# Head pairs of a hybrid decoder layer: unrolled TensorE loop, an earlier first projection, gate eighths between value transposes, one weight rounded later

## The chip, the cores and the metric

The kernel runs on one core of one Trainium2 chip. The metric is the device time of one execution in microseconds (us). TensorE, VectorE, ScalarE, GpSimd and SyncE stand in the profile as PE, DVE, ACT, POOL and SP; PEld is TensorE's loading of weights, and a q behind an engine's name (SPq, POOLq) marks what its sequencer does, among it the issue of a DMA.

## The reference

One step of a decoder layer over 512 prompt rows and 8 sample rows, all in float32. What matters here is the part between the input projection and the output:

```python
xn = rmsnorm(x, norm1_g)
q, k, v, glu, gates = split(xn @ w_in)          # 3 groups x 8 heads x 64 for each of q, k, v
q, k = rmsnorm(q), rmsnorm(k)                    # per head
for g in range(3):                               # window, dilation: (128,1) (512,4) (2048,16)
    out[g], lse[g] = dilated_attention(q[g], k[g], v[g])
a = combine(out, lse) @ w_attn_out
u = glu_a * sigmoid(glu_b)
c = silu(layernorm(causal_dwconv(u, width=31))) @ w_conv_out
g_a, g_c = split(gates)
h = x + (sigmoid(g_a) * a + sigmoid(g_c) * c) @ w_o
y = h + relu(rmsnorm(h) @ w_ff1)**2 @ w_ff2
```

The outputs are y for both row groups, the keys and values, and the updated caches of the sample rows, which are copied from DRAM to DRAM.

## The kernel before

Every projection is made of units. A unit is one 1024 x 128 block of a weight: SP loads it into one of two buffers `w_raw` (`load`, L460), ScalarE rounds it to `w_high` (`cast`, L1011), VectorE makes the rest `w_low` (`split`, L1286), and TensorE multiplies it in 48 matmuls (`unit`, L690): eight slices of 128 rows, three products (high by high, high by low, low by high), two halves of 260 columns. A load waits for the split of the unit two before it, a cast for the matmuls of the unit two before it. One eighth of a unit is six matmuls.

The layer is worked in stages: 16 units of the GLU in a loop, then four head pairs (this change), then 8 units of the second gate (`U_CGATE`), the convolution's output, the attention's output, `w_o` and the two halves of the channel mixer. The head pairs are a loop over `tt` with two pairs `t2` written out in it, on TensorE, ScalarE, VectorE and SP alike; GpSimd has all four written out. A pair has 11 units: nine projections `project(i)` (three groups of q, of k and of v, two heads of 64 columns each) and two blocks of the first gate (`gate_parts`, cut in eighths that fill TensorE's gaps).

PSUM has eight banks. Banks 0 to 5 make three double banks, `pair(0)` to `pair(2)`, which the projections use in turn. In the attention of a pair banks 0 and 1 hold the scores, 2 and 3 the outputs, and 4 and 5 the gate. Banks 6 and 7 alternate for transposes and sums of squares; `tb_free` counts how often ScalarE has freed one of them.

The order within a pair on TensorE: the projections with the sums of the squares in between (`sums`, L579), the transposes of three key blocks, `score(0)`, the transposes of three value blocks (`kv_transposes`, L586) and of the new rows (`new_transposes`, L592), four gate eighths, and then for each quarter s of the queries: `turn(s)` (transposes of the probabilities, L617), `score(s + 1)` (L604, L608), gate eighths, `attend(s)` (L630), gate eighths. ScalarE copies the transposed blocks out in the same order, makes `exponent(0)` behind the last of these copies, copies the transposed probabilities, and at the end of the pair copies the outputs to `attn` (L998) and `far_b` (L999; both count `o_norm`) and the second gate block (`gate_copy(1)`, which first casts the weight of the next pair's second projection). VectorE normalises q and k, runs the taps of the convolution, takes the minimum for the exponentials (`maximum`, L1254), and ends the pair with `dots` (L1270, L1273), the products of cached keys and new queries. Between its two `dots` stands the split of the next pair's second projection. The queries for `dots` go through DRAM: GpSimd stores the new rows when ScalarE has copied them, waits, and loads them back into `q01` and `q2` (L1618 to L1622). Behind that it stores the gate and the sums of the exponentials, and adds two channel tiles to `c_sum`, for which the first matmuls behind `U_CGATE`'s first unit wait (L750).

Of the kernel before, what the change touches and what calls it, by code (L numbers as in the profile page):

```python
# [85 lines left out]
U_QKV = U_GLU + 16  # L86
PER_T = 9 + 2
# [8 lines left out]
SQ_TREE = ((0, 1, 2, 0), (2, 3, 4, 0), (0, 2, 0, 2), (4, 5, 6, 0), (6, 7, 8, 0), (4, 6, 0, 5), (0, 4, 0, 6))  # L96


GATE_FIRST = 4
GATE_PARTS = ((2, 2), (2, 1), (2, 1), (1, 1))  # L100
TB_PER_T = 30
TAP_SLOTS = (3, 3, 3, 4, 4, 4, 5, 5, 3, 3, 3, 3, 3)
# [13 lines left out]
def build_step(nc, x_prompt, x_sample, cache_k1, cache_v1, cache_k2, cache_v2, cache_k3, cache_v3,  # L116
# [13 lines left out]
    with ctx:  # L130
# [221 lines left out]
        v_done = sem("v_done")  # L352
# [184 lines left out]
        def qkv_pair(pe, unit, tt, t2):  # L537
# [11 lines left out]
                return 6 + n % 2  # L549

            def project(i):
                if i < 2:
                    pe.wait_ge(o_norm, cnt(2, 2))
                elif i == 2:
                    pe.wait_ge(gate_copied, cnt(2, 2))
                else:
                    pe.wait_ge(norm_done, cnt(6, i - 2))
                unit(U_QKV + PER_T * t2 + i, 2 * PER_T, tt, pair(i % 3), x_high, x_low).then_inc(unit_done, 1)
# [87 lines left out]
            pe.wait_ge(v_done, cnt(3, 2))  # L646
            score(0)
            kv_transposes(v_feat[:, 0, :])
            kv_transposes(v_feat[:, 1, :])
            new_transposes(qk[:, 0:G, :])  # L650
            pe.wait_ge(v_done, cnt(3, 3))
            kv_transposes(v_feat[:, 2, :])
            new_transposes(qk[:, G:2 * G, :])
            new_transposes(v_feat[:, :, :])
            gate_parts(GATE_FIRST)
            pe.wait_ge(tb_free, cnt(TB_PER_T, 19 + 2))
            for s in range(NB):
                turn(s)
# [13 lines left out]
        def _(pe):  # L672
# [57 lines left out]
            pe.wait_ge(head_ones_done, 1)  # L730


            with pe.Fori(0, 2) as tt:
                for t2 in range(2):
                    qkv_pair(pe, unit, tt, t2)
            pe.wait_ge(o_norm, 2 + 8)

            def tile(n, b, it):

                pe.wait_ge(tile_free, at_(n + 1, b, it))  # L740
                return pair(n % 2)


            for j in range(8):
                unit(U_CGATE + j, 0, 0, tile(j, 0, 0), x_high, x_low).then_inc(unit_done, 1)
                if j == 0:
                    pe.wait_ge(c_summed, 1 + KT)
                    for h in range(2):
                        for odd in range(2):
                            mm = pe.matmul(ps[:, 4 + h, 0:HT], ones[:, :], c_sum[:, odd, h * HT:(h + 1) * HT], start=odd == 0, stop=odd == 1)  # L750
                    mm.then_inc(mean_done, 1)
                if j == 1:
                    pe.wait_ge(tb_free, 2 + 4 * TB_PER_T)
                    for k in range(KT):
                        mm = pe.transpose(ps[0:CW - 1 + TS, 6 + k // 4, (k % 4) * P:(k % 4 + 1) * P],
                                          u_in[:, k, TP:UW], ident[:, :])
                    mm.then_inc(ut_done, 1)
                if j == 3:
                    pe.wait_ge(csq_sum, KT - 1)
                    pe.wait_ge(ut_copied, 1)  # L760
                    for h in range(2):
                        mm = pe.matmul(ps[:, 6 + h, 0:HT], ones[:, :], ln_sq[:, 0, h * HT:(h + 1) * HT], start=True, stop=True)
                    mm.then_inc(var_done, 1)
                if j == 2:
                    pe.wait_ge(s_red, 2 * NB)
                    pe.wait_ge(centred, KT)
                    at = 0
                    for g in range(G):
                        n = SROWS[g]
                        mm = pe.transpose(ps[0:64, 4, at:at + n], s_score[0:n, g, :], ident[0:n, 0:n])  # L770
                        at += n
                    mm.then_inc(s_tr, 1)
                if j == 5:
                    pe.wait_ge(s_pn, 1)
                    at = 0
                    for g in range(G):
                        n = SROWS[g]
                        mm = pe.transpose(ps[0:n, 5, g * 64:(g + 1) * 64], s_prob[:, at:at + n], ident[0:64, 0:64])
                        at += n
                    mm.then_inc(s_ptr, 1)  # L780
# [130 lines left out]
        def act_pair(act, cast, done, tt, t2):  # L911
# [26 lines left out]
            for i in range(9):  # L938
                if i == 8:
# [1 line left out]
                    act.wait_ge(rows_free, cnt(1, 1))  # L941
                    copy_bank(k_tok[:, :, 0, :], P, 512, True).then_inc(tb_free, 1)
                    copy_bank(k_tok[:, :, 1, :], P, 512, True).then_inc(tb_free, 1)
                next_cast(i)
                done(U_QKV + PER_T * t2 + i, 2 * PER_T, tt)
                if i < 6:
                    act.activation(halves(square[:, i % 2, :]), pair(i % 3), ACT.Square).then_inc(sq_done, 1)
# [35 lines left out]
                act.activation(halves(gate_stage[:, f, :]), pair(2), ACT.Copy).then_inc(gate_copied, 1)  # L983

            exponent(0)
            for s in range(NB):
                c0 = 0 if s else P
                for hh in range(2):
                    n = tb[0]
                    tb[0] += 1  # L990
                    act.wait_ge(tb_full, cnt(TB_PER_T, n + 1))
                    act.activation(probs_t[:, hh, c0:TP], ps[:, 6 + n % 2, c0:TP], ACT.Copy).then_inc(tb_free, 1)
                if s + 1 < NB:
                    exponent(s + 1)
                if s == 0:
                    gate_copy(0)
# [203 lines left out]
        def dve_pair(dve, split, tt, t2):  # L1200
# [29 lines left out]
                    dve.scalar_tensor_tensor(qk[:, i, TP:T], ps[:, n + 1, TP - HT:HT], gain, rs[:, TP:T],  # L1230
                                             ALU.mult, ALU.mult).then_inc(norm_done, 1)

            for i in range(9):
                split(U_QKV + PER_T * t2 + i + 2, 2 * PER_T, tt)
                if i < 6:
                    dve.wait_ge(sq_done, cnt(6, i + 1))
# [3 lines left out]
                                      ALU.subtract).then_inc(sq_split, 1)  # L1240
                if 1 <= i <= 6:
                    norm(i - 1)
                if i < 8:
                    taps(i)

            def maximum(s):

# [8 lines left out]

            maximum(0)
            taps(8)
            for s in range(NB):
                if s + 1 < NB:  # L1260
                    maximum(s + 1)
# [483 lines left out]
```

## Time and profile before

| what | value |
|---|---|
| timed runs | 1072.02, 1072.15, 1073.77 us; median 1072.15 |
| span of the profiled execution | 1068.9 us |
| what lies around the span, against the median | 3.25 us |
| TensorE busy | 1011.3 us, 95% of the span |
| VectorE, ScalarE, GpSimd busy | 56%, 41%, 12% |
| TensorE's mean granted clock | 0.982 of full |

The profile is that of one execution; its span runs from the first instruction to the last, and the page gives no other time for that execution. All places in the trace are in us from the span's start. The four head pairs lie between about 126 and 476 us. TensorE's matmuls are pipelined: one is drawn longer than the step from its start to the next one's start, so the end of a matmul that is followed by a gap lies somewhat behind the time from which the next could have started.

### The profile page before, as it was taken

How to read it: one execution, taken by the hardware profiler on the slowest of the kernel's cores; microseconds unless marked ns; L12 is line 12 of the kernel's file. 1: busy time of each engine (PE TensorE's matmuls, PEld its weight loads, DVE VectorE, ACT ScalarE, POOL GpSimd, SP SyncE). 2: the span in 40 equal slices, each digit the busy share in tenths (PEclk: the TensorE clock that was granted, in tenths of full speed). 3: DMA queues.
4: the chain of work that ended last, by engine and by line, in shares of the span. 5: the costliest groups of instructions: out<-in, count | busy, mean ns of one | idle time of the engine just before them, and what ended most of it. 6: DMA issues, size and time to landing. Idle time of an engine off the chain costs nothing.

```text
span 1068.9 us, 21864 instructions
## 1 busy us (share of the span) xinstructions
PE 1011.3 (95%) x8334; PEld 981.4 (92%) x8334; DVE 603.5 (56%) x904; ACT 434.5 (41%) x712; POOL 130.9 (12%) x190
## 2 busy tenths in 40 slices
PE   2899999999989999999599999999999999999998
PEld 2899999899889889988588989999999999999998
DVE  3677788689678788876534454554432224443221
ACT  4424335635634544563631433344531115443221
POOL 4000010340330240045000022200000000000000
PEclk8999999999999999999799999999999999999999
DMA  6232686777788569358325222444444443443542
GB/s 181 80 97 80 207 275 207 194 258 237 190 235 296 164 170 346 117 137 248 118 84 201 77 76 80 126 130 132 134 148 129 137 148 121 145 144 122 168 138 69
DMA packets 173332, 169.58 MB, mean 159 GB/s; under 512 B 8171, under 2 KB 163083, under 8 KB 170552
## 3 DMA queue, kind: packets, MB, share of 16 engines
q1 hardware_dynamic: 163271, 138.49, 41.1%
q0 software_dynamic: 9984, 30.09, 10.1%
q8 instruction: 47, 0.77, 0.3%
q14 instruction: 30, 0.24, 0.1%
HBM read 159.19 MB, written 64.86 MB: 210 GB/s over the span
## 4 chain that ended last, share of the span: by engine, by line
PE 84%; DMA 4%; ACT 3%; DVE 3%; issue 2%; POOL 1%; SPq 1%; DVEq 0%; ACTq 0%; POOLq 0%
PE ps L690 76%; DMA w_raw<-in_w_in_dram 3%; PE ps L630 1%; PE ps L617 1%; ACT w_high L1011 1%; DMA chan_rows<-in_norm_g_dram 1%; PE ps L579 1%; PE ps L586 1%; POOL gate_a L1693 1%; PE ps L806 1%; PE ps L604 1%; PE ps L608 0%; PE ps L795 0%; DVE w_low L1286 0%; DVE conv L1417 0%
## 5 line engine op out<-in xcount | busy, mean ns | idle before, releaser
L1286 DVE TENSOR_TENSOR w_low<-w_raw,w_high 128x1024 fp32r<-128x1024 f32 x152 | 189.6, 1248 | 333.4 <-ACT w_high L1011 333.2
L1011 ACT ACTIVATE w_high<-w_raw 128x1024 fp32r<-128x1024 f32 x152 | 161.0, 1059 | 495.2 <-PE ps L690 442.6
L690 PE MATMUL ps<-x_high,w_high 128*128 128x260 f32 x1600 | 330.6, 288 | 15.1 <-DVE w_low L1286 7.6
L690 PE MATMUL ps<-x_high,w_low 128*128 128x260 f32 x1600 | 324.5, 285 | 0.0
L690 PE MATMUL ps<-x_low,w_high 128*128 128x260 f32 x1600 | 324.1, 284 | 0.0
L690 PEld LDWEIGHTS ps<-x_high,w_high 128*128 128x128 f32 x1600 | 249.1, 190 | 21.0 <-issue 8.7
L690 PEld LDWEIGHTS ps<-x_high,w_low 128*128 128x128 f32 x1600 | 249.0, 190 | 0.0
L690 PEld LDWEIGHTS ps<-x_low,w_high 128*128 128x128 f32 x1600 | 249.0, 190 | 0.0
L1194 DVE SCALAR_TENSOR_TENSOR conv<-u_in,chan,conv x240 | 167.9, 746 | 9.4 <-DVE conv L1194 7.9
L690 PE MATMUL ps<-hid_high,w_high 128*128 128x260 f32 x512 | 103.7, 284 | 0.0
L690 PE MATMUL ps<-hid_high,w_low 128*128 128x260 f32 x512 | 103.1, 283 | 0.0
L690 PE MATMUL ps<-hid_low,w_high 128*128 128x260 f32 x512 | 102.9, 283 | 0.0
L690 PEld LDWEIGHTS ps<-hid_high,w_high 128*128 128x128 f32 x512 | 78.9, 189 | 0.2
L690 PEld LDWEIGHTS ps<-hid_high,w_low 128*128 128x128 f32 x512 | 78.9, 188 | 0.0
L690 PEld LDWEIGHTS ps<-hid_low,w_high 128*128 128x128 f32 x512 | 78.8, 188 | 0.0
L690 PE MATMUL ps<-c_high,w_high 128*128 128x260 f32 x256 | 53.4, 291 | 1.8 <-DVE gate_a L1487 1.8
L690 PE MATMUL ps<-c_low,w_high 128*128 128x260 f32 x256 | 52.7, 288 | 0.0
L690 PE MATMUL ps<-c_high,w_low 128*128 128x260 f32 x256 | 52.5, 287 | 0.0
L1708 POOL DMA_DIRECT2D out_dram<-y_tok x6 | 4.7, 788 | 353.6 <-ACT ys_tok L1165 353.6
L690 PEld LDWEIGHTS ps<-c_high,w_high 128*128 128x128 f32 x256 | 40.8, 195 | 4.9 <-issue 3.1
L690 PEld LDWEIGHTS ps<-c_low,w_high 128*128 128x128 f32 x256 | 40.6, 194 | 0.0
L690 PEld LDWEIGHTS ps<-c_high,w_low 128*128 128x128 f32 x256 | 40.5, 193 | 0.0
(245 smaller groups left out, 1039.4 us busy)
## 6 DMA issues: line engine op xcount, KB each, us to landing
w_raw<-in_w_in_dram SPq DMA_DIRECT2D x68, 512.0 KB, 4.4
w_raw<-in_w_ff_dram SPq DMA_DIRECT2D x64, 512.0 KB, 4.0
out_dram<-in_cache_v_dram SPq DMA_DIRECT2D x64, 256.0 KB, 8.1
out_dram<-in_cache_k_dram SPq DMA_DIRECT2D x64, 256.0 KB, 4.0
out_dram<-in_cache_k_dram SPq DMA_DIRECT2D x8, 1022.0 KB, 9.0
out_dram<-in_cache_v_dram SPq DMA_DIRECT2D x8, 1022.0 KB, 10.0
k<-in_cache_k_dram POOLq DMA_DIRECT2D x8, 512.0 KB, 8.8
q<-new_qkv POOLq DMA_DIRECT2D x8, 512.0 KB, 7.7
```

The costliest lines, as they stand in the source:

```text
L579: mm = pe.matmul(ps[:, nb, 0:HT], head_ones_r[:, :], part[:, i % 2, h * HT:(h + 1) * HT], start=part is sq_high, stop=part is sq_low)
L586: mm = pe.transpose(ps[:, nb, blk * P:(blk + 1) * P], src[:, blk * P:(blk + 1) * P], ident[:, :])
L604: mm = pe.matmul(ps[:, hh, 2 * P - n:2 * P], qk[hp, 0, here], qk[hp, 3, k0:k0 + n], start=True, stop=True)
L617: mm = pe.transpose(ps[:, nb, n * P:(n + 1) * P], probs[:, hh, n * P:(n + 1) * P], ident[:, :])
L630: mm = pe.matmul(ps[hp, nb, here], v_tok[:, kb, g, hp], probs_t[:, hh, n * P:(n + 1) * P], start=first, stop=last)
L690: mm = pe.matmul(out[:, h, :], w[:, k, n0:n0 + P], x[:, k0 + k, h * HT:(h + 1) * HT], start=(first and k == 0 and n == 0), stop=(last and ...
L806: mm = pe.matmul(ps[:, 6 + y, :], head_sel[:, j - 1, :], row_w[:, y, :, :].rearrange("p b c -> p (b c)"), start=True, stop=True)
L1011: act.activation(w_high[a % 2][:, :, :], w_raw[a % 2][:, :, :], ACT.Copy).then_inc(cast_done, 1)
L1194: dve.scalar_tensor_tensor(dst, src, w, dst, ALU.mult, ALU.add).then_inc(tap_done, 1)
L1286: dve.tensor_tensor(w_low[a % 2][:, :, :], w_raw[a % 2][:, :, :], w_high[a % 2][:, :, :].bitcast(F32), ALU.subtract).then_inc(split_done, 1)
L1693: pool.tensor_tensor(gate_a[:, n, :], gate_a[:, n, :], gate_c[:, n, :], ALU.add).then_inc(merged, 1)
L1708: pool.dma_start(yp[:, :, n * P:(n + 1) * P], y_tok[:, n % 2, :, :]).then_inc(y_out[n % 2], 16)
```

## The change

Four edits, all within the head pairs and the first units behind them.

- TensorE's loop over `tt` becomes plain Python, so that the four pairs are written out. The loops of ScalarE, VectorE and SP stay.
- The first projection of a pair waits for the exponentials of the pair before (`exp_done`), which were the last to read banks 0 and 1, instead of for the copies of its outputs (`o_norm`). The second projection, which writes banks 2 and 3, keeps that wait. Behind the last pair the first unit of `U_CGATE` does the same; its second unit waits for `o_norm`, and the matmuls of the mean, in banks 4 and 5, for `gate_copied`.
- The four gate eighths that stood behind the value transposes are put one by one between them. Since the gate is written to banks 4 and 5, the wait for the third value copy (`v_done`) goes ahead of the first of them.
- The cast of the pair's second gate block (unit 10 of the pair) moves on ScalarE from ahead of the last value copies to behind `exponent(0)`, and its split on VectorE from ahead of `maximum(0)` to behind the ninth group of taps.

```diff
-GATE_FIRST = 4
@@ qkv_pair (TensorE)
             def project(i):
-                if i < 2:
+                if i == 0:
+                    if t2 or tt:
+                        pe.wait_ge(exp_done, cnt(16, 0))
+                elif i == 1:
                     pe.wait_ge(o_norm, cnt(2, 2))
                 elif i == 2:
                     pe.wait_ge(gate_copied, cnt(2, 2))
...
             score(0)
             kv_transposes(v_feat[:, 0, :])
+            pe.wait_ge(v_done, cnt(3, 3))
+            gate_parts(1)
             kv_transposes(v_feat[:, 1, :])
+            gate_parts(1)
             new_transposes(qk[:, 0:G, :])
-            pe.wait_ge(v_done, cnt(3, 3))
             kv_transposes(v_feat[:, 2, :])
+            gate_parts(1)
             new_transposes(qk[:, G:2 * G, :])
+            gate_parts(1)
             new_transposes(v_feat[:, :, :])
-            gate_parts(GATE_FIRST)
             pe.wait_ge(tb_free, cnt(TB_PER_T, 19 + 2))
@@ tensor
-            with pe.Fori(0, 2) as tt:
+            for tt in range(2):
                 for t2 in range(2):
                     qkv_pair(pe, unit, tt, t2)
-            pe.wait_ge(o_norm, 2 + 8)
...
+            pe.wait_ge(exp_done, 4 * 16)
 
             for j in range(8):
+                if j == 1:
+                    pe.wait_ge(o_norm, 2 + 8)
                 unit(U_CGATE + j, 0, 0, tile(j, 0, 0), x_high, x_low).then_inc(unit_done, 1)
                 if j == 0:
+                    pe.wait_ge(gate_copied, 2 + 8)
                     pe.wait_ge(c_summed, 1 + KT)
@@ act_pair (ScalarE), in the loop over the nine projections, and behind it
-                next_cast(i)
+                if i < 8:
+                    next_cast(i)
...
             exponent(0)
+            next_cast(8)
@@ dve_pair (VectorE)
-            for i in range(9):
+            for i in range(8):
                 split(U_QKV + PER_T * t2 + i + 2, 2 * PER_T, tt)
...
-                if i < 8:
-                    taps(i)
+                taps(i)
...
             maximum(0)
             taps(8)
+            split(U_QKV + PER_T * t2 + 8 + 2, 2 * PER_T, tt)
```

## Rows read from the trace of the kernel before

**Rows 1.** The page's first part: busy us of each engine, share, instructions.

```profile
PE 1011.3 (95%) x8334; PEld 981.4 (92%) x8334; DVE 603.5 (56%) x904; ACT 434.5 (41%) x712; POOL 130.9 (12%) x190
```

**Rows 2.** TensorE's waits: who waited for whom; us, times, longest us.

```profile
PE ps L690 <- issue: 3.6, 1, 3.6
PE ps L690 <- ACT far_b L999: 2.7, 3, 0.9
PE ps L586 <- ACT k_tok L928: 2.7, 4, 0.7
...
PE ps L750 <- POOL c_sum L1653: 2.6, 1, 2.6
...
PE ps L586 <- ACT v_tok L928: 1.4, 4, 0.4
PE ps L592 <- ACT v_tok L928: 1.4, 4, 0.4
```

**Rows 3.** The chain of work between pairs two and three: start, us, what.

```profile
299.09 1.09 ACT far_b L999
300.18 2.83 issue
303.01 13.30 PE ps L690 x96
316.31 0.47 PE ps L579 x4
```

**Rows 4.** The same chain between pairs one and two.

```profile
214.53 11.76 PE ps L690 x96
226.29 0.47 PE ps L579 x4
```

**Rows 5.** Windows: busy us by engine, then PEclk, DMA share, GB/s.

```profile
303.00:306.80 3.80, 3.79 (x19) 3.80 (x20) 2.87 (x3) 0.00 (x0) 3.78 (x8) 0.55 0.87 269
```

**Rows 6.** TensorE's timeline, tail of pair two: start, us, instruction, idle before.

```profile
271.47 0.66 PE L586 MATMUL ps<-ident,v_feat 128*128 128x128 f32 x4
...
279.46 0.70 PE L604 MATMUL ps<-qk 64*128 64x256 f32 x4
...
298.99 0.40 PE L690 MATMUL ps<-x_high,w_low 128*128 128x260 f32 x2
```

**Rows 7.** ScalarE's timeline over the same tail.

```profile
270.27 1.06 ACT L1011 ACTIVATE w_high<-w_raw 128x1024 fp32r<-128x1024 f32 x1 [3.62 <-PE ps L690]
...
276.02 0.48 ACT L928 ACTIVATE new_tok<-ps 8x384 f32<-8x384 f32 x1 [0.22 <-PE ps L592]
276.40 0.34 ACT L977 ACTIVATE probs<-ps,stat 128x128 f32<-128x128 f32 x1
...
277.90 0.19 ACT L977 ACTIVATION_READ_ACCUMULATOR probs<-ps,stat 128x1 f32 x1
```

**Rows 8.** VectorE's timeline, end of pair two.

```profile
297.69 2.28 DVE L1270 TENSOR_TENSOR k<-k,q 128x2048 f32<-128x2048 f32 x1
...
304.80 1.22 DVE L1273 TENSOR_REDUCE s_score<-k 67x1024 f32 x1
```

**Rows 9.** VectorE's timeline, end of pair one.

```profile
214.04 2.29 DVE L1270 TENSOR_TENSOR k<-k,q 128x2048 f32<-128x2048 f32 x1 [2.03 <-DMA q<-new_qkv]
...
218.67 1.21 DVE L1286 TENSOR_TENSOR w_low<-w_raw,w_high 128x1024 fp32r<-128x1024 f32 x1
```

**Rows 10.** GpSimd's timeline: the first query loads of pairs one and two.

```profile
200.42 1.86 POOL L1618 DMA_DIRECT2D q<-new_qkv  x2 [3.57 <-DMA new_qkv<-new_tok]
...
284.82 1.86 POOL L1618 DMA_DIRECT2D q<-new_qkv  x2 [2.25 <-DMA new_qkv<-new_tok]
```

**Rows 11.** SP's timeline: two weight loads in the tail of pair two.

```profile
272.77 0.39 SPq L460 DMA_DIRECT2D w_raw<-in_w_in_dram  x1
...
287.23 0.39 SPq L460 DMA_DIRECT2D w_raw<-in_w_in_dram  x1
```

**Rows 12.** The tile `q`, all pairs: from issue to landing.

```profile
DMA to landing us min/median/max: 6.2/9.7/13.0
```

## The prediction

> **What bounds the kernel now.** I read the page's list of engines first. TensorE is busy for 95% of the span and no other engine for more than 56% [rows 1], so an edit is worth what it takes out of TensorE's idle time. Next came who waited for whom, on TensorE alone. Of its waits, the change can touch six kinds [rows 2]: one of 3.6 us put down to "issue", three of 0.9 us behind the copy into `far_b`, twelve short ones inside the value transposes (2.7 + 1.4 + 1.4 = 5.5 us), and 2.6 us behind GpSimd's `c_sum`. That is 14.4 us, the most there is to win beside the clock. Each wait was then located: the chain of work for the two ends of the head pairs that matter [rows 3, 4], the granted clock of the stretch behind the long wait [rows 5], and the timelines of the engines around one tail [rows 6 to 8].
>
> The reader is to see three things. The "issue" wait sits where the loop over `tt` jumps back: ScalarE's copy was over at 300.18 and TensorE still took 2.83 us more [rows 3]. The next two projections then took 13.30 us, where the same 96 matmuls take 11.76 behind the first pair [rows 3, 4]. The granted clock in that stretch was 0.55 of full [rows 5], so most of it ran at 1.2 GHz in place of 2.4, after an idle stretch of some 3.6 us; the 0.9 us waits brought no such loss. And VectorE, with half the work, is at each end of a pair not free: it multiplies keys by queries and only then splits the weight of the next pair's second projection [rows 8, 9].
>
> **The change, part by part.** Positions are those of the second pair unless said.
>
> *Unrolled loop and the earlier first projection.* The last two matmuls of the gate start at 298.99 [rows 6]. At the usual pitch (11.76 us for 48 pairs of matmuls, 0.245) the next could start at 299.23. The first projection now waits only for exponentials that were over long before, so that is its earliest start. Two projections at 11.76 end at 311.0; before, the sums that follow began at 316.31 [rows 3]. So this end can give at most 5.3 us. At the ends of the first and third pair the same slot stood empty for the 0.92 us of the wait and 0.16 more (a matmul pair is drawn 0.40 long and leaves 0.245 behind the next), 1.08 us each. Behind the fourth pair the first gate projection starts as much earlier, but then TensorE waits for `c_sum` [rows 2], whose chain starts at the same copies as before: that end gives 0, and its 2.6 us become about 3.4.
>
> The Trainium skill (Runtime: NRT & Kernel Launch, Instruction fetch mechanics) says that instructions are prefetched in sequence only, and that a taken branch to code no longer held must wait for a fetch. The one "issue" wait, at this loop and at none of the short ones, agrees. The same rule speaks against the full gain: ScalarE's and VectorE's pair loops stay, and they would pay at the same place.
>
> Their price is shown nowhere, as both waited for TensorE there anyway. The bounds are 0 and TensorE's own 2.83 [rows 3]; I take 2, nearer to the row. By the rule it would be the whole 2.83, and the sum 0.8 us smaller. VectorE ends the second pair at 304.80 + 1.22 = 306.0 [rows 8].
>
> *Gate eighths between the value transposes.* This fills the twelve short waits, but the work is only moved. Before, four eighths ran from the last small transposes to the probability transposes, and the exponentials hid under them. Now nothing lies there. From the first value transposes at 271.47 [rows 6] I lay the row of work end to end: value blocks 0.5 each, an eighth 0.72 with 0.08 for each switch of kind (estimated), small ones 0.25. The last small transposes then end at about 277.2, so ScalarE's last copy moves from 276.02 to 277.2 and the exponentials from 276.40 to 277.58 [rows 7]. They still take 1.69 us (277.90 + 0.19 - 276.40). The second half of the probability transposes waits for the last one: 279.3, and the score matmuls start at 279.7 instead of 279.46 [rows 6]. So each pair loses 0.24 us here: 1.0 for four. The bounds are the 1.39 us per pair of the waits won in full, if the exponentials were hidden after all, and a loss of 0.5 if every switch cost double. I take the loss, because the order on ScalarE (copies, then exponentials) is fixed.
>
> *One cast and split later.* ScalarE's cast (1.06 us at 270.27, [rows 7]) leaves the time before the last value copies. They start there now, and I estimate them done at 271.4, while TensorE comes to the new wait on `v_done` at 272.0 (271.47 + 0.5): cost 0. Behind the exponentials (279.3) the cast ends at about 280.3 and the split at 281.5. The second maximum waits behind that split on VectorE, some 0.6 us later than its scores (estimated at 280.9), and ScalarE's exponentials and then TensorE's next probability transposes wait for it. Those stand behind two eighths, a multiplication with the values and two more eighths, about 5 us after the score matmuls, and maximum and exponentials need about 3: hidden by a few tenths. With that cover gone, up to 0.5 us per pair is lost.
>
> Two queues notice the move. GpSimd's stores start at ScalarE's last small copy, so they and the queries that it reads back move 1.2 us. SP loads the second weight of the next pair when the split is done: from 272.77 to 281.5, with three cache copies queued behind it, just ahead of its next load at 287.23 [rows 11]. These 1.3 MB now fall on GpSimd's stores and on the queries' own transfers. Before, the queries were issued 2.25 us after the stores; in the first pair 3.57 [rows 10]. I add 0.6 us (bounds 0 and the difference of these, 1.3). So queries come 1.8 us later.
>
> *What that does to the ends.* In the first pair the queries were already late: VectorE stood 2.03 us for them and began at 214.04; its split ended 5.84 later [rows 9]. Now 215.8, so the split ends at 221.7; the second projection, which could have started at 213.45 + 0.24 + 5.88 = 219.6, waits for it. The sums come at 221.8 + 5.88 = 227.7, before at 226.29 [rows 4]: a loss of 1.4 in place of the gain of 1.08.
>
> In the second pair the second query block is issued at 285.8 and lands after 6.2 to 13.0, 9.7 in the median [rows 10, 12]: 295.5, and VectorE began at 297.69 [rows 8]. Now 297.3 by the median, up to 300.6, against 297.9: I take a wait of 0.8. The split ends at 297.9 + 0.8 + 5.84 = 304.6, under the 305.4 at which TensorE wants it. VectorE ends its pair at 307.1, returns at 309.1 and needs about 2.8 (its split 1.2, as in [rows 9], and an estimated 1.6 for the halves of the squares) until TensorE can sum: 311.9, where TensorE would be ready at 311.2. Gain 316.31 - 311.9 = 4.4. The third pair has no jump behind it and the same wait: 1.08 - 0.24 = 0.8. The fourth loses 0.24.
>
> Sum: -1.4 + 4.4 + 0.8 - 0.2 = 3.6. I take off 0.3, since the third pair's projections now run as close upon GpSimd's key loads as the others' do. Forecast: 3.3 us less. The profiled span is 1068.9 and the median of the runs 1072.15; the 3.25 us around the span I leave as they are. The span should be 1065.6 and the time 1068.9 us.
>
> **The rivals.**
> 1. *The whole gain.* Queries land in time, the loops that stay cost nothing and switches of kind are free: 5.3 + 1.08 + 1.08 = 7.5, so 1064.7. For it: the median landing leaves the second and third pair 0.6 us of room even now. Against it: the first pair's 2.03 us of waiting [rows 9] is there before anything moves.
> 2. *Slower: the queries come late in all pairs.* They pass behind the load that was moved onto them. If they come d later than I take it, the three ends lose 3d less the room (0.8 in the second, 0.8 in the third): 3.3 + 1.6 - 3d. It decides from d = 1.6, where nothing is left; beyond 2.3 the kernel is measurably slower. At d = 2.6, 1075.1. For it: landings of 13.0 are there [rows 12]. Against: the moved load has 5.7 us (287.23 - 281.5) to itself before the next one is issued [rows 11].
> 3. *The clock falls at `c_sum`.* Its wait becomes 3.4 us, near the 3.63 after which half clock was seen [rows 2, 5], and the price there was 13.30 - 11.76 = 1.5: 1070.4. Against: the 2.6 of before did not do it.
> 4. *The change doesn't do what it says.* The 2.83 us are those of fetching far code and stay when the code is straight: the gain at the second end falls from 4.4 to about 0 and the time is 1073.2. Against: the ends behind the first and third pair are straight code and show no "issue".
>
> **How the numbers follow.** My forecast 0.50 (1066.5 to 1070.5), the rivals in order 0.22, 0.08, 0.12 and 0.08. From these the range: below 1064.5 lies half of the first rival, a tenth; above 1072.6 the second and about a third of the fourth, a tenth. A change of 0.2% (2.1 us) is about what a measurement of this kernel can tell from none. Faster by more (under 1070.0): most of the forecast, 0.44, and the first rival, 0.66. Within it: 0.06 of the forecast, the third and fourth rival and 0.02 of the second, 0.28. Slower: 0.06.
>
> **What would show it.** Right, if the profile after has no "issue" wait on TensorE and no low clock near 303; no waits in the value transposes, but a new one of about 1.5 us before the probability transposes; VectorE waiting for the queries in the first pair by more than 2.03; and a first projection that joins the gate's matmuls without a gap, while the second one waits behind the first pair. Wrong, if the second score matmuls come much earlier after the first value transposes than the 8.0 us of before (279.46 - 271.47), or if the gap behind the second pair is gone and the sums still come at 316.

## The result, and the profile after

The changed kernel is slower: 1080.51 us in the median of four runs (1076.14 to 1090.0) against 1072.21 of before, a ratio of 1.0094 (95% interval 1.005 to 1.0137; the ratios here are taken over the single runs and differ a little from the quotients of the medians). I had forecast 1068.9. The profiled execution, the fastest of the four, took 1076.14 us, its span 1074.4.

The engines' busy times (first part of the page after) are nearly those of [rows 1]:

```profile
PE 1016.4 (95%) x8334; PEld 987.1 (92%) x8334; DVE 606.6 (56%) x904; ACT 435.2 (41%) x712; POOL 135.0 (13%) x190
```

TensorE's waits after (who waited for whom; us, times, longest us):

```profile
PE ps L695 <- DVE w_low L1297: 12.2, 4, 5.0
...
PE ps L619 <- ACT new_tok L937: 5.6, 4, 1.4
...
PE ps L759 <- POOL c_sum L1664: 3.8, 1, 3.8
```

All that the change aimed at in [rows 2] is gone: "issue", `far_b`, the twelve waits in the value transposes. Three kinds came or grew. One is foreseen, the wait for the last small copies ahead of the probability transposes. `c_sum` went from 2.6 to 3.8 us, where I had 3.4. And by TensorE's timeline three waits of 1.28, 4.84 and 1.08 us for a split stand at the three ends of pairs (the longest of the four, 5.0, is not in the pairs). The one in the middle is followed by half clock (1.2 GHz): 0.50 from 310.4 to 317.2 in the row of windows (span of time, busy us by engine, PEclk, DMA share, GB/s). The same clock came behind the exposed exponentials of the first pair (194.4 to 197.8) and of the fourth, and behind the wait for `c_sum` (491.4 to 494.8).

```profile
310.40:317.20 6.80, 4.92 (x23) 4.95 (x24) 4.08 (x3) 0.00 (x0) 4.05 (x5) 0.50 0.56 185
460.60:464.00 3.40, 3.40 (x21) 3.14 (x19) 3.40 (x12) 1.99 (x8) 3.40 (x6) 0.50 0.89 215
```

Where the split's lateness comes from is read backwards. VectorE's timeline at the second end after; [rows 8] has the same of before:

```profile
303.40 2.29 DVE L1281 TENSOR_TENSOR k<-k,q 128x2048 f32<-128x2048 f32 x1 [3.35 <-DMA q<-new_qkv]
305.83 2.29 DVE L1284 TENSOR_REDUCE s_score<-k 128x2048 f32 x1
308.03 4.10 DVE L1297 TENSOR_TENSOR w_low<-w_raw,w_high 128x1024 fp32r<-128x1024 f32 x1
...
313.42 1.22 DVE L1284 TENSOR_REDUCE s_score<-k 67x1024 f32 x1
318.13 1.23 DVE L1297 TENSOR_TENSOR w_low<-w_raw,w_high 128x1024 fp32r<-128x1024 f32 x1 [3.50 <-issue]
```

VectorE waits 3.35 us for queries, its split takes 4.10 us in place of 1.22, and behind the last reduce stand 3.50 us without a releaser. Further back, the chain of work after, at the first end (start, us, what):

```profile
196.74 6.12 DMA new_qkv<-new_tok
...
203.14 0.94 POOL q L1629
204.09 12.04 DMA q<-new_qkv
...
216.22 2.30 DVE k L1281
...
220.85 1.21 DVE w_low L1297
```

And the timelines of GpSimd and of SP after, over the same stretch:

```profile
195.57 2.11 POOL L1646 DMA_DIRECT2D new_qkv<-new_tok  x3
203.14 1.85 POOL L1629 DMA_DIRECT2D q<-new_qkv  x2 [5.46 <-DMA new_qkv<-new_tok]
```
```profile
195.58 0.39 SPq L459 DMA_DIRECT2D w_raw<-in_w_in_dram  x1
196.24 0.54 SPq L468 DMA_DIRECT2D out_dram<-in_cache_k_dram  x1
197.08 2.30 SPq L468 DMA_DIRECT2D out_dram<-in_cache_v_dram  x2
```

SP's moved weight load is issued 0.01 us after GpSimd begins to issue the stores of the new rows, with its three copies behind it. GpSimd then waits 5.46 us for those small stores (3.57 before, [rows 10]), in the second pair 5.25 (2.25).

To compare kernels I use periods: from the first key transposes of one pair to those of the next, and from the fourth pair's to the matmuls of `c_sum`, all from TensorE's timeline. They leave out what lies ahead of the first pair's key transposes: these begin at 177.5 to 180.6 us, at about 180 in the seven profiles with half clock from 142 to 145, where nothing was changed. A period is that of one profiled execution, a median that of all runs. The kernels below `after` were timed in three sets, `unroll_wait` to `rows_first`, `unroll_only` to `dve_unrolled_sums_in_tail` and `copies_early` to `all_three`; the medians of before in them are 1071.35, 1071.92 and 1072.54 us. All kernels, by what the next section tells of them:

| kernel | median us | ratio to before (95%) | 1 to 2 | 2 to 3 | 3 to 4 | 4 to `c_sum` |
|---|---|---|---|---|---|---|
| before | | 1 | 85.72 | 90.02 | 86.47 | 45.32 |
| after | 1080.51 | 1.0094 (1.005 to 1.0137) | 88.02 | 92.30 | 86.08 | 47.01 |
| unroll_wait | 1068.86 | 0.9972 (0.9958 to 0.9986) | 87.16 | 86.91 | 86.25 | 45.44 |
| no_late_cast | 1071.41 | 1.001 (0.9991 to 1.003) | 85.90 | 87.14 | 88.56 | 47.46 |
| late_cast_only | 1083.49 | 1.0111 (1.0085 to 1.0138) | 90.22 | 91.80 | 90.22 | 44.47 |
| rows_first | 1071.79 | 1.0001 (0.9983 to 1.0019) | 86.96 | 87.50 | 85.60 | 45.46 |
| unroll_only | 1067.46 | 0.9957 (0.9941 to 0.9973) | 85.82 | 86.82 | 85.75 | 45.36 |
| dve_unrolled | 1066.17 | 0.9948 (0.9929 to 0.9967) | 85.48 | 86.94 | 86.36 | 45.45 |
| sums_in_tail | 1065.34 | 0.994 (0.9917 to 0.9963) | 84.64 | 86.34 | 84.69 | 45.50 |
| dve_unrolled_sums_in_tail | 1063.11 | 0.9915 (0.9891 to 0.9938) | 84.61 | 84.66 | 84.62 | 45.42 |
| copies_early | 1076.8 | 1.0038 (1.0022 to 1.0055) | 87.62 | 89.15 | 91.71 | 45.49 |
| no_gate_move | 1080.54 | 1.0058 (1.0035 to 1.0081) | 91.21 | 91.62 | 90.30 | 44.64 |
| all_but_cast | 1066.34 | 0.9947 (0.9928 to 0.9967) | 85.11 | 85.13 | 85.87 | 45.96 |
| all_three | 1069.91 | 0.9975 (0.9961 to 0.9988) | 85.42 | 87.03 | 87.10 | 46.54 |

### The profile page after: what moved, and what is told of

Same layout as the page of the kernel before. It is cut to its first block, busy times and chain, and to the rows that moved or that the text cites. A ratio compares the mean times of both kernels' runs of the same rounds, so it can differ in the third digit from the quotient of the medians.

```text
span 1074.4 us, 21715 instructions
## 1 busy us (share of the span) xinstructions
PE 1016.4 (95%) x8334; PEld 987.1 (92%) x8334; DVE 606.6 (56%) x904; ACT 435.2 (41%) x712; POOL 135.0 (13%) x190
## 4 chain that ended last, share of the span: by engine, by line
PE 77%; DMA 9%; DVE 5%; POOL 3%; issue 3%; ACT 2%; SPq 1%; DVEq 0%; ACTq 0%; POOLq 0%
PE ps L695 71%; DMA q<-new_qkv 3%; DMA w_raw<-in_w_in_dram 3%; DMA new_qkv<-new_tok 2%; DVE w_low L1297 1%; PE ps L588 1%; DMA chan_rows<-in_norm_g_dram 1%; ACT w_high L1022 1%; PE ps L581 1%; POOL out_dram L1644 1%; DVE k L1281 1%; POOL gate_a L1704 1%; PE ps L815 1%; DVE conv L1205 1%; PE ps L804 0%
## 5 line engine op out<-in xcount | busy, mean ns | idle before, releaser
L1297 DVE TENSOR_TENSOR w_low<-w_raw,w_high 128x1024 fp32r<-128x1024 f32 x152 | 192.3, 1265 | 338.4 <-ACT w_high L1022 334.6
L695 PEld LDWEIGHTS ps<-x_high,w_high 128*128 128x128 f32 x1600 | 250.3, 192 | 19.1 <-issue 10.2
```

Of the source, the lines that this page charges most:

```text
L695: mm = pe.matmul(out[:, h, :], w[:, k, n0:n0 + P], x[:, k0 + k, h * HT:(h + 1) * HT], start=(first and k == 0 and n == 0), stop=(last and ...
L1297: dve.tensor_tensor(w_low[a % 2][:, :, :], w_raw[a % 2][:, :, :], w_high[a % 2][:, :, :].bitcast(F32), ALU.subtract).then_inc(split_done, 1)
```

## The experiments

The theories after the result: **N**, the moved weight load with its cache copies delays the stores of the new rows, and through them the queries and the split; **R1**, the gate eighths do it, since they start GpSimd later; **R2**, the clock falls in the thinner tail; **R3**, written-out code is slow to fetch.

### Parts of the change alone, and the stores first

`unroll_wait` keeps the written-out loop and the early first projection alone: the hunks of the eighths, the cast and the split of the diff above are taken back.

> Only the unrolled loop and the earlier first projection; gate eighths, cast and split stand as before. Theory N (the moved weight load and its cache copies delay the stores of the new rows, and through them the queries and the next split): that load stays where it was, so the stores land within 2.3 to 3.6 us as before. Gains: at the second pair's end 316.31 - 311.9 = 4.4 us (VectorE's own jump, 3.5 us in the profile after, holds the rest), 0.9 at the third, 0.3 at the first, where the queries are late anyway: 1066.6 us, 1065 to 1069. Rival R3 (the written-out code of TensorE is itself slow to fetch): no gain, 1072 or above. Rivals R1 (the gate eighths do the harm) and R2 (the clock falls in the thinner tail, through the gate eighths) expect what N expects.

`no_late_cast` takes back only the move of the cast and its split.

```diff
-                if i < 8:
-                    next_cast(i)
+                next_cast(i)
...
-            next_cast(8)
...
-            split(U_QKV + PER_T * t2 + 8 + 2, 2 * PER_T, tt)
```

> The change with the cast and the split put back to their old places; the gate eighths stay between the value transposes. N: the stores land in time again. The new wait on v_done now costs about 0.4 us per pair and the exponentials follow 1.6 us later than before, so each pair loses about 0.6 us against unroll_wait and the queries come 1.6 us later: 1069.5 us, 1068 to 1072, and GpSimd waits under 3.6 us for the new rows. R1 (the gate eighths, through GpSimd's later start, make the loss): 1076 or above. R2 (the clock): low clock behind the probability transposes and 1074 or above.

`late_cast_only` has only that move, on the kernel before (the same lines the other way round).

> The kernel before with only the cast and the split moved; TensorE's loop, waits and gate eighths as before. N: GpSimd waits 4 us or more for the new rows in three pairs, the queries are late by 2 to 4 us, the first and the third pair's ends lose about 2.6 and 0.7 us, the second nothing, since TensorE's own jump covers it there: 1075.5 us, 1073.5 to 1079. R1, R2 and R3 (the gate eighths, the clock, or the code make the loss): not slower than before, 1069 to 1072.5.

`rows_first` is the whole change with GpSimd's three stores of the new rows ahead of its six stores of keys and values:

```diff
+                for n in range(3):
+                    pool.dma_start(scratch[n][:, :, col], new_tok[:, n, :, :]).then_inc(new_stored, 16)
                 for src, dst in ((k_tok, pk), (v_tok, pv)):
                     ...
-                for n in range(3):
-                    pool.dma_start(scratch[n][:, :, col], new_tok[:, n, :, :]).then_inc(new_stored, 16)
                 pool.wait_ge(new_stored, 48 * t + 48)
```

> The whole change, with GpSimd's three stores of the new rows issued ahead of its six stores of keys and values instead of behind them, so that they are under way 4 us before SP's moved load. N: the wait for them falls from 5.2 us per pair to under 1, the queries land some 4 us earlier, no end of a pair waits for them, and the gains stay: 6.4 less 1.0 for the gate eighths, 1067 us, 1065 to 1070. R2 (the clock falls in the tail): the low clock stays and so does the time, 1075 or above. R3 (the code): 1075 or above.

The cast's move alone costs 1.11%, and taking it back, or storing the new rows first, brings the changed kernel to the time of before. GpSimd's four waits for the stores add up to 10.2 us before and in `no_late_cast`, 20.9 after, and in `late_cast_only`, as its view of the tile `q` says (who was waited for; us, times):

```profile
  DMA new_qkv<-new_tok: 24.3, 4
  DMA q<-new_qkv: 13.6, 3
```

With the stores first GpSimd waits for none. So N holds. R1 falls: `late_cast_only` has no moved eighths and is the slowest. R3 falls: `unroll_wait` is faster than before. R2 falls as the main cause: `rows_first` has the same thin tail, half clock in its first pair too, and lies at the time of before; what the clock took of the whole change stands further down.

Two of the expected times were missed. `late_cast_only` is 4.5 us above its range: the first and the third end lose 4.5 us each, where 2.6 and 0.7 were expected, and TensorE's own jump took 4.96 us behind `far_b`, in place of the 2.83 of before. `rows_first` is 1.8 us above its range: GpSimd no longer waits, but the queries still land late, and VectorE waits 0.96 and 1.19 us for them in the second and third pair.

And `unroll_wait` gave 3 us, at the upper edge of what was expected. Its VectorE at the first end, and GpSimd beside it:

```profile
221.66 1.22 DVE L1279 TENSOR_REDUCE s_score<-k 67x1024 f32 x1 [0.15 <-DVE k L1276]
223.11 3.63 DVE L1292 TENSOR_TENSOR w_low<-w_raw,w_high 128x1024 fp32r<-128x1024 f32 x1 [0.24 <-ACT w_high L1017]
```
```profile
223.09 2.56 POOL L1659 TENSOR_TENSOR c_sum<-c_sum,conv 128x520 f32<-128x520 f32 x2
```

The first projection is earlier, so the cast and the split of the third weight are, and this split now falls on GpSimd's two additions. It takes as long as they do and 1.07 us more, and VectorE comes last at this end. And at the second end VectorE stands for 4.46 us with nothing that released it:

```profile
308.82 1.22 DVE L1279 TENSOR_REDUCE s_score<-k 67x1024 f32 x1
314.50 1.23 DVE L1292 TENSOR_TENSOR w_low<-w_raw,w_high 128x1024 fp32r<-128x1024 f32 x1 [4.46 <-issue]
```

### What the unrolled loop's gain runs into

`unroll_only` has only TensorE's written-out loop.

```diff
-            with pe.Fori(0, 2) as tt:
+            for tt in range(2):
```

> The kernel before with TensorE's loop over tt written out and nothing else: the first projection still waits for the outputs' copies. Theory S (the earlier first projection gives nothing at the ends of the first and third pair, because the split of the next second projection then falls on GpSimd's c_sum and takes 3.6 us in place of 2.4): 1068.9, within 1 us of the run that had both edits. Theory T (the early start is worth its 1.08 us at three ends): about 2 to 3 us longer than that run, 1071 to 1072.

The intervals of the two runs overlap, and `unroll_only` lies 1.4 us under S's time: the early first projection gives nothing that could be measured in the whole. S's reason is not what the traces show, though. For that, part a period in two: from the key transposes to the next sums (the end of a pair lies in it), and from there to the next key transposes, which takes 37.33 us where nothing holds TensorE up. The first part, in us:

| kernel | first end | second | third |
|---|---|---|---|
| before | 48.39 | 52.69 | 48.43 |
| after | 50.39 | 54.80 | 48.63 |
| unroll_only | 48.41 | 49.32 | 48.42 |
| unroll_wait | 47.59 | 49.41 | 47.62 |
| dve_unrolled | 47.66 | 47.66 | 47.62 |
| sums_in_tail | 47.31 | 48.85 | 47.30 |
| dve_unrolled_sums_in_tail | 47.29 | 47.33 | 47.29 |

At the first and third end the early projection does win 0.8 us each, of T's 1.08, although the split takes 3.63 us there and only 2.50 and 2.52 in `unroll_only`. In the profiled execution it is lost again behind the sums: 39.57 and 38.63 us to the next key transposes, against 37.41 and 37.33 in `unroll_only`. In the first pair a weight load landed late, and TensorE waited 1.22 us at 248.05 for what VectorE makes behind it. The chain of work of `unroll_wait`:

```profile
231.12 13.38 DMA w_raw<-in_w_in_dram
```

In `unroll_only` the same load landed in 11.73 us and nothing waited. So T's time is refuted, and S's is nearer, but not for the reason that S gives. Whether the late landing belongs to the edit or to the execution is not shown.

`dve_unrolled` is `unroll_wait` with VectorE's loop written out too.

```diff
-            with dve.Fori(0, 2) as tt:
+            for tt in range(2):
```

> Loop written out and early first projection, and VectorE's loop over tt written out as well. Theory J (the 4.46 us that VectorE stood behind its second pair were its own jump back): no idle time without a releaser on VectorE there, the split of the third pair's second projection follows the last reduce at once, but then falls on c_sum (3.6 us in place of 1.2). The sums come about 1.7 to 2 us earlier and the time is about 1067. Rival (the 4.46 us are something else, such as VectorE's handing over to the next pair): they stay, and the time stays at 1068.9.

The idle time without a releaser is gone, and the split meets `c_sum` as expected:

```profile
304.39 1.22 DVE L1279 TENSOR_REDUCE s_score<-k 67x16 f32<-67x1024 f32 x1
306.08 3.65 DVE L1292 TENSOR_TENSOR w_low<-w_raw,w_high 128x1024 fp32r<-128x1024 f32 x1 [0.48 <-ACT w_high L1017]
```

So J is right about whose wait it was; in the whole time the intervals of the two kernels still overlap. From the second pair's key transposes to the next sums TensorE took 47.66 us (310.87 - 263.21) against 49.41 (316.85 - 267.44): 1.75 won. The period of that pair stays all the same, 86.94 against 86.91: in this execution a weight load issued at 314.12 took 13.04 us, and its split held TensorE up at 330.71. The chain of work of `dve_unrolled`:

```profile
314.12 13.04 DMA w_raw<-in_w_in_dram
...
328.36 1.22 DVE w_low L1292
```

`sums_in_tail` is `unroll_wait` with the stores first, and with GpSimd's additions to `c_sum` for one pair made in the tail of the next (the last pair's stay):

```diff
+                for n in range(3):
+                    pool.dma_start(scratch[n][:, :, col], new_tok[:, n, :, :]).then_inc(new_stored, 16)
+                if t:
+                    channel_sums(t - 1)
                 for src, dst in ((k_tok, pk), (v_tok, pv)):
...
-                pool.wait_ge(c_summed, 2 * t + 1)
...
+                if t == 3:
+                    channel_sums(t)
```

> Loop written out and early first projection; GpSimd stores the new rows ahead of the keys and values, and adds to c_sum one pair later, between its two groups of stores. Theory S (the split slowed by c_sum is the wait at the first and third pair's ends): the split takes 1.2 us at all three ends, TensorE's waits for sq_low or w_low there go, 1.4 and 0.9 us are won, and the second end stays because VectorE's own jump sets it: 1066.5. Rival (the split is slow for another reason, or TensorE waits for something else next): 1068 to 1069.

All splits at the ends are back at 1.21 to 1.23 us, the first and third period fall to 84.64 and 84.69, and the second end keeps 3.71 us of VectorE's jump. The time is 1.2 us under S's. But of the 2.5 and 1.6 us by which those two periods fall only 0.3 each is won at the ends, where S put 1.4 and 0.9. The rest lies behind the sums, which take 37.33 and 37.39 us: the weight loads land after 10.5 and 11.7 us there, in place of 13.4 and 12.4, and TensorE does not wait. That the two edits together pay is shown; which of them does it, and why the loads land sooner, is not.

`dve_unrolled_sums_in_tail` has both edits.

> Both edits together. Theories J and S: neither the jump nor c_sum delays any of the three splits, and the three ends give 1.4, 4.2 and 0.9 us against the run with the loop written out and the early first projection: about 1063 to 1064, near the bound of the first end's arithmetic. Rival (TensorE's clock or the queries set the ends next): 1066 to 1067.

It is the fastest, 0.85% under before, and each of the three periods is 84.6 (47.3 to the sums and 37.33 behind them). Around the second end TensorE has no gap and full clock (row of windows, columns as above):

```profile
300.00:320.00 20.00, 20.00 (x169) 20.00 (x169) 17.13 (x21) 8.82 (x14) 6.80 (x11) 1.00 0.83 281
```

### Load or copies, and what the eighths and the cast cost by themselves

`copies_early` is the whole change with the three copies behind the moved load issued behind the load before it.

```diff
-                        if i < 8:
-                            copy_rows(i // 4, i // 2 % 2, tt * 4 + 2 * t2 + i % 2)
...
+                        if i == 0:
+                            cache_copies(0)
+                            cache_copies(1)
+                        elif 2 <= i < 8:
+                            cache_copies(i)
```

> The whole change, with the three cache copies that stood behind the moved weight load (unit 1 of the pair) issued behind the load before it, so that only the load's 0.5 MB and nothing else is issued beside the new rows. Theory N1 (the 0.8 MB of copies make most of the burst): GpSimd's wait for the new rows falls from 5 to 6 us to about 3 to 4 and the time to 1074 to 1076. Theory N2 (the weight load alone does it, since it is issued at the same instant as the stores): the wait stays at 5 us or more and the time at 1078 to 1081.

GpSimd's waits for the stores are 16.1 us in four, 4.0 each: of the 10.7 us that the whole change added to them 5.9 stay with the load alone, and 4.8 went with the copies. Both lie between the theories, nearer to N1: 4.0 us is the top of N1's range, and 1076.8 is 0.8 above it. Load and copies share the wait about evenly; the intervals of the times of `after` and `copies_early` just overlap.

`no_gate_move` is the whole change with the four eighths behind the transposes, as before.

```diff
-            gate_parts(1)
...
             new_transposes(v_feat[:, :, :])
+            gate_parts(4)
```

> The whole change without the gate eighths between the value transposes: the four eighths stand behind the transposes again and cover the exponentials; loop, first projection and the later cast stay. Theory N (the late load is what costs, and it now is issued even a little closer to GpSimd's stores, which start 1.2 us earlier): queries late as before, time 1077 to 1081, no new wait ahead of the probability transposes. Theory C (the gate's move took part in the loss, since it exposed 1.4 us of exponentials in each pair and started the stores later): 4 us or more faster than the whole change, 1072 to 1076.

Theory N holds, its time too: 22.4 us of waits for the stores, no wait ahead of the probability transposes, and TensorE waits 4.8 us for the split at every one of the three ends (TensorE's timeline):

```profile
223.22 0.77 PE L692 MATMUL ps<-x_high,w_high 128*128 128x260 f32 x2 [4.83 <-DVE w_low L1294]
...
314.42 0.77 PE L692 MATMUL ps<-x_high,w_high 128*128 128x260 f32 x2 [4.82 <-DVE w_low L1294]
...
406.01 0.77 PE L692 MATMUL ps<-x_high,w_high 128*128 128x260 f32 x2 [4.82 <-DVE w_low L1294]
```

`all_but_cast` and `all_three` put the moved eighths, and then the late cast too, into the fastest kernel.

> The best combination so far (loop of TensorE and VectorE written out, early first projection, new rows stored first, c_sum one pair later) with the gate eighths between the value transposes added; the cast stays early. By the prediction's step the eighths lose 0.24 us per pair by themselves, since the exponentials lose their cover: 1064. Rival (they win the 1.39 us of waits per pair, since queries no longer matter): 1057 to 1058. Another (the exposed wait lets TensorE's clock fall): 1066 or more.

> The whole change, with the late cast too, with VectorE's loop written out, new rows stored first, and c_sum one pair later. Theory N: with the stores ahead of the load the late cast costs nothing more and the time is that of the run without it, within 1.5 us (about 1064). Rival (the late cast has a second price, such as the transfers of keys and queries that the late load slows, or exponentials that wait behind the split): 3 us or more longer.

The eighths lose more than the prediction's step, 1.0 us for four pairs: 3.2 us between the medians (1066.34 - 1063.11). The two kernels were timed in different sets and their intervals overlap, but the periods of the two profiles say 2.8. That is the number of the theory of the clock, not its reason: no half clock shows in the four pairs of `all_but_cast`.

The late cast then costs 3.6 more, so theory N was too simple. Two causes show. The late split now falls on the additions that were moved into the tail, in the second, third and fourth pair; the second pair's VectorE and GpSimd in `all_three`:

```profile
279.61 3.24 DVE L1297 TENSOR_TENSOR w_low<-w_raw,w_high 128x1024 fp32r<-128x1024 f32 x1 [5.05 <-ACT w_high L1022]
```
```profile
279.19 2.56 POOL L1643 TENSOR_TENSOR c_sum<-c_sum,conv 128x520 f32<-128x520 f32 x2
```

The second maximum waits behind that split, and from the second score matmuls to the third TensorE takes 7.08 us in these three pairs and 6.03 in the first: 3.2 us in all. And with the stores ahead, the load falls on what GpSimd issues next, the queries' own transfers. Views of the tile `q`, from issue to landing, of `dve_unrolled_sums_in_tail`, `all_but_cast`, `all_three` and `rows_first`:

```profile
DMA to landing us min/median/max: 8.4/11.2/12.4
```
```profile
DMA to landing us min/median/max: 8.3/11.6/13.0
```
```profile
DMA to landing us min/median/max: 9.5/14.0/15.4
```
```profile
DMA to landing us min/median/max: 10.4/14.5/16.6
```

With the late load queries take 2.4 us longer to land in the median (14.0 against 11.6), and as long in `rows_first`, where the additions are not moved. VectorE waits 6.7 us for them in `all_three`, 3.0 without the late cast, and TensorE 1.07 and 1.14 us for the split at the second and third end.

## Why the prediction was wrong

The step that failed is the one on the queues: "I add 0.6 us (bounds 0 and the difference of these, 1.3). So queries come 1.8 us later." The mechanism was named there, and its place in the code was right; the size was not. In the mean GpSimd's wait grew from 2.55 to 5.2 us, 2.7 instead of 0.6, and both bounds lie far under it, since I had taken them from two waits that had no weight load issued beside them. The load that I placed at 281.5, behind the split, came at its place (283.61 in a pair that began 2.23 late) and met the stores within 0.01 us. Against rival 2 I had looked at the next load, 5.7 us behind, and not at these stores. Rival 2, which I gave 0.08, is what happened: the queries were late in three pairs.

The time is 11.6 us off (1080.51 against 1068.9). Of these 8.8 lie in the span, between the 1065.6 I forecast and 1074.4. The other 2.8 lie around it: in every run on record an execution takes 1.7 us more than its span, so my 3.25 held 1.5 us by which the profiled execution of before was faster than the median, and the one after is 4.4 faster than its median. That is scatter between executions, which no step of mine could give. The 8.8, step by step:

- *First end.* Forecast a loss of 1.4 by sums at 227.7; they came at 228.05, in a pair that began at the same place (177.66 against 177.73). Nearly right: by the measure used for the other ends (50.39 us against 48.39) it lost 2.0.
- *Second end.* Forecast a gain of 4.4; it lost 2.1 (54.80 us from the key transposes to the next sums against 52.70). This end holds 6.5 of the 8.8 us. Less the 2.23 by which this pair began late, the queries' product came 2.5 later than I had it (303.40 - 2.23 - 298.7). The split took 4.10 us in place of 1.21, being late enough to meet `c_sum`: 2.9. VectorE's jump took 3.50 in place of 2: 1.5. Together 6.9; the work between split and sums was 0.45 shorter than estimated. TensorE, at half clock behind its wait for the split, was ready only 0.1 us before VectorE (320.11 + 0.24 against 320.48): two paths end together here.
- *Third end.* Forecast a gain of 0.8; 48.63 us against 48.44, a loss of 0.2, by the same wait (VectorE stood 2.46 us for queries).
- *VectorE's jump.* "The bounds are 0 and TensorE's own 2.83": 3.3 to 4.5 us in the runs that keep the loop, over the upper bound. The Trainium skill (Runtime: NRT & Kernel Launch, Instruction fetch mechanics) tells of a fetch behind a taken branch for the engines in general; the runs agree, since the wait goes with the branch (`dve_unrolled`); the fetch itself no run shows. I had priced it from one row of another engine, and even TensorE's jump took 4.96 in another kernel (`late_cast_only`).
- *A split beside `c_sum`.* Not in the sum at all: I put the meeting at nothing without a reason. The trace of before had it, two splits of 2.38 and 2.49 us in the pairs among those of 1.2. I read only the split between the two products [rows 9], and not the next one (VectorE and GpSimd before, end of pair one):

```profile
222.31 2.38 DVE L1286 TENSOR_TENSOR w_low<-w_raw,w_high 128x1024 fp32r<-128x1024 f32 x1
```
```profile
221.03 2.57 POOL L1653 TENSOR_TENSOR c_sum<-c_sum,conv 128x520 f32<-128x520 f32 x2
```

- *Gate eighths and cast.* "So each pair loses 0.24 us here": from the first value transposes to the second score matmuls the change takes 8.03 us against 7.99, a loss of 0.04: as small as I had it only by luck. The parts are larger and go opposite ways. With the cast early the eighths take 8.53, a loss of 0.5 (`no_late_cast`); with the cast late and no eighths it is 7.19, a gain of 0.8 (`no_gate_move`). The exposed exponentials and the new wait of 1.4 us came as described, and the late split stayed hidden, as I had it: 6.03 us from there to the third score matmuls in the second and third pair, as before. In the first and the fourth pair half clock followed the wait, and these took 7.55, 1.5 us more (in `no_late_cast` the third and the fourth). So the fourth period lost 1.7 where I had 0.2; it lost 0.1 to 0.2 in the runs that expose the exponentials as well but kept the clock there (`rows_first` 45.46, `copies_early` 45.49).
- *Straight code, the first projection.* Right: no "issue" wait on TensorE, and the first projection joins the gate's matmuls. By themselves the loop gives 4.6 us and both 3.0 (0.43% and 0.28%), their intervals overlapping, not the 5.5 of the expectation (1066.6 against 1072.15). Of that VectorE's jump explains a part (3.3 us won at the second end, where 4.4 were expected); the first and third end gave 0.8 each, and the late weight loads took it back.
- *The other rivals.* The half clock of rival 3 came: the wait for `c_sum` was 3.8 us, and 3.4 us at 0.5 followed. It cost nothing in the end, since the half clock further behind was shorter by as much (13.7 us against 17.1 before), and from those matmuls to the end it is 583.3 us against 583.6. Rival 4 falls with the "issue" wait gone, and rival 1 with the queries late.

What stays open: why a weight load in the middle of a pair lands after 13 us in one execution and not in the other, and so how much of a period of one execution is chance; and why half clock follows the 1.4 us wait in some pairs and not in others.

## What to carry to other kernels

A cast or split moved off a busy engine takes its load and everything queued behind that load with it: look for the small, waited-for transfer that is issued at the same instant, and price the meeting from rows that show one, not from waits that had no such load beside them. When an engine is made earlier, list what its neighbours do at the new times: here two splits walked into GpSimd's additions. And write out the loop of every engine whose jump lies on the path, since the slowest of them keeps the gain. ScalarE's and SP's loops stayed, and cost TensorE nothing that shows at the second end of the fastest kernel. With VectorE's loop written out too, the stores first, and the additions moved, the first two of the four edits give 0.85%; with the gate eighths added, and with the late cast added to these, it came out slower.

## What the runs showed of the hardware

A split on VectorE and GpSimd's additions to `c_sum` do not run side by side. In most meetings the split waits: 3.63 us beside additions of 2.56 us, 1.07 more; 2.38 before, where it began 1.29 us before their end (222.31 against 221.03 + 2.57), 1.09 more; 1.22 alone. In the first pair of the changed kernel it was the additions that took longer, 5.13 us in place of 2.57, and the split at 224.49 in the midst of them took 1.21. The Trainium skill (SBUF — State Buffer, SBUF: two separate sides) says that VectorE and GpSimd share a port pair as an exclusive lock, which a VectorE operation with two inputs from SBUF needs against a GpSimd one that reads SBUF. The runs agree in the size. They do not always in who keeps it: by the Trainium skill the one that starts first does, yet the split at 308.03 began before the additions at 308.53 and took 4.10 us, and in `copies_early` one at 399.17 before those at 399.81 took 4.25 (GpSimd's spans are rough in a profile).

A jump back of VectorE's loop cost 3.3 to 4.5 us, and TensorE's 2.83 behind `far_b` in the trace of before and 4.96 in `late_cast_only`: the price is not one number.
